# Storing keys and queries of two head groups by blocks, with one score matmul per item, and weighting the first half's attention records on VectorE

## The chip, the cores and the metric

One Trainium2 chip, eight cores, one program on all of them. Each core computes 2048 of the 2 x 8192 tokens of a decoder layer and reads the 2048 tokens before them as a halo. The metric is the device time of the slowest core in microseconds (us), as the median of several runs. Engines are named TensorE (PE, its weight loads PEld), VectorE (DVE), ScalarE (ACT), GpSimd (POOL) and SyncE (SP).

## The reference, cut to what matters

```
xn = rms_norm(h);  proj = xn @ w_in            # u_pool | q | k | v, 512 + 3 * 1536 columns
y_pool = pool_mixer(u_pool)                    # trailing means of 2, 4, 8, 16 tokens
# attention: 3 groups of 4 heads, (window, dilation) = (128, 1), (512, 4), (2048, 16)
# each group: tokens split into `dilation` strided sequences, blocks of 128 queries,
# keys = the block before and the block itself
scores = einsum(q_block, k_two_blocks) / sqrt(128) + bias, masked
out, lse = softmax(scores) @ v_two_blocks      # and its log denominator
alpha = softmax over the 3 groups of lse       # per token and head slot
y_attn = out * alpha
h = h + concat(y_pool, y_attn) @ w_out
h = h + (silu(hn @ w_gate) * (hn @ w_up)) @ w_down
h = h + sigmoid(rms_norm(h) @ w_ple_gate) * (p @ w_ple_proj);  y = rms_norm(h)
```

## The kernel before, in words

The host stores the tokens so that the transposed activations `xa` (128 features x 16 x 2048 tokens) and the halo `tail` can be read by every group. The attention part works through the groups 2, 1, 0 (dilation 16, 4, 1). For each head of groups 1 and 0 there are 9 projections, called fills here: K in five pieces c = 0 to 4 (c = 0 is the halo, 512 columns in group 1 and 128 in group 0) and Q in four. A fill is 16 matmuls of `xa` against one weight piece into one of three PSUM banks (L740), and is then copied to `KT[j % 2]` or `QT[j % 2]` as bf16: by ScalarE where c is even, by VectorE where it is odd (L1086, L1088, L1105, L1108). The tiles are written in the order in which the columns come, so the 128 tokens of one block lie 4 elements apart in group 1 and 16 apart in group 0.

An item is one block of 128 queries of one head; there are 64 in each group, and they run in pairs while the next head is projected. Its steps are S (scores of two items into one bank: queries are the weights, the 256 keys stream; L835 where both key blocks are one access pattern, L838 where each block has its own matmul), BI (bias and row minimum, VectorE, L1630), EX (exponential, ScalarE, L1242), T (transposes of the probabilities, L846, copied by VectorE, L1114), PV (times values, L867, copied by ScalarE, L1118) and a DMA of the record to DRAM. `wait_head` makes S wait until all nine pieces of its head are copied.

While the last head's items run, the pool mixer starts: U fills copied to `uT` (L1131), running sums `Tp` and `pooled` on VectorE (L1648, L1657), a matmul M (L884) copied to `hn` and `mo` (L1146). For each block of 128 tokens of the first half, `mix_block` then loads the record tile `recf` (L1265), computes 12 factors on VectorE (steps FC and FD, L1676 to L1701), and multiplies the 12 x 128 record values by them (step FS). FS of the first half is a GpSimd instruction (L1862), FS of the second half one of VectorE (L1708). The transposes MT (L893) wait for FS, and the output projection W (L759) for them.

All engines follow one list, `ORDER`, sorted by planned times that are written out by hand; each engine takes its own steps from it in that order. GpSimd has besides the issues of all weight loads (`ring`, L1852) in its queue, between the FS steps.

Of the kernel before, what the change touches and what calls it, by code (L numbers as in the profile page):

```python
# [488 lines left out]
def build(counts, final):  # L489
# [25 lines left out]
    with ExitStack() as st:  # L515
        def sig(name):
            return Signal(nc, st, name, counts, final)
# [126 lines left out]

        scaled = [sig("scaled_pool"), sig("scaled_dve")]
        h_in = [[sig(f"h_in{b}_{s}") for s in range(3)] for b in range(8)]
# [47 lines left out]
        def item_keys(i):  # L694

            key = ITEMS[i]
            g = key[0]
            if g == 2:
                _, p, q, hh = key
                qv = Q2[:, hh, q * 128:(q + 1) * 128]  # L700
                kv = [K2[p % 2][:, hh, :].rearrange("p (a b n) -> p a b n", a=2, b=2)[:, :, q, :]]
                vs = [V2[p % 2][:, 2 * a + q, hh * 128:(hh + 1) * 128] for a in range(2)]
                return qv, kv, vs
            _, j, a = key
            K_, Q_ = KT[j % 2], QT[j % 2]
            if g == 1:
                r, n = divmod(a, 4)
                qv = Q_[:, every(r * 512 + n, 128, 4)]
                if n == 0:
                    kv = [K_[:, r * 128:(r + 1) * 128], K_[:, every(512 + r * 512, 128, 4)]]  # L710
                else:
                    kv = [K_[:, 512 + r * 512:1024 + r * 512].rearrange("p (i n) -> p n i", n=4)[:, n - 1:n + 1, :]]
                vs = [V1[:, r * 5 + n + d, j * 128:(j + 1) * 128] for d in range(2)]
                return qv, kv, vs
            m, n = divmod(a, 4)
            tb = 4 * n + m
            prev = None if tb == 0 else (a - 4 if m > 0 else 12 + n - 1)
            qv = Q_[:, every(a, 128, 16)]
            if prev is None:
                kv = [K_[:, 0:128], K_[:, every(128, 128, 16)]]  # L720
            else:
                kv = [K_[:, every(128 + prev, 128, 16)], K_[:, every(128 + a, 128, 16)]]
            vs = [V0[:, 0 if prev is None else 1 + prev, j * 128:(j + 1) * 128], V0[:, 1 + a, j * 128:(j + 1) * 128]]
            return qv, kv, vs

        def wait_head(eng, g, j, what):
# [5 lines left out]
        def tensor_program():  # L732
# [31 lines left out]
            for s in ORDER:  # L764
# [54 lines left out]
                elif k == "S":  # L819
# [11 lines left out]
                    for e in range(2):  # L831
                        qv, kv, _ = item_keys(i + e)
                        dst = psum(s)[:, e * 256:(e + 1) * 256]
                        if len(kv) == 1:
                            inst = nc.tensor.matmul(dst.rearrange("p (a n) -> p a n", a=2), qv, kv[0], start=True, stop=True)  # L835
                        else:
                            for a in range(2):
                                inst = nc.tensor.matmul(dst[:, a * 128:(a + 1) * 128], qv, kv[a], start=True, stop=True)  # L838
                    inst.then_inc(filled.sem, filled.tick(s))
# [201 lines left out]
        def copy_out(eng, is_act, s):  # L1041
# [32 lines left out]
            elif k in ("Q2", "Q"):  # L1074
                if k == "Q2":
                    _, p, hh = s
                    if p >= 1:
                        eng.wait_ge(filled, ("S", even(LAST_ITEM[(2, p - 1)])))
                    dst, src = Q2[:, hh, :], src[:, 0:256]
                else:  # L1080
                    _, g, j, c = s
                    wait_kq(eng, g, j)
                    dst = QT[j % 2][:, (c - 1) * 512:c * 512]
                eng.wait_ge(filled, s)
# [14 lines left out]
            elif k == "K":  # L1099
# [3 lines left out]
                if c == 0:  # L1103
                    n = 512 if g == 1 else 128
                    put(KT[j % 2][:, 0:n], src[:, 0:n]).then_inc(done.sem, done.tick(s))  # L1105
                else:
                    o = 512 if g == 1 else 128
                    put(KT[j % 2][:, o + (c - 1) * 512:o + c * 512], src).then_inc(done.sem, done.tick(s))  # L1108
            elif k == "T":
# [466 lines left out]
        def vector_program():  # L1576
            nc.vector.memset(epst[:], EPS).then_inc(eps_set.sem, eps_set.tick(0))
            for s in ORDER:
# [106 lines left out]
                elif k == "FD":  # L1685
                    _, t, b = s
                    rv = recf[(8 * t + b) % 3]
                    if 8 * t + b > 1:
# [14 lines left out]
                                                         in1=fsum[:].unsqueeze(1).broadcast_to([128, 3, 4]), op=ALU.mult))  # L1703
                elif k == "FS" and s[1] == 1:
                    _, t, b = s
# [107 lines left out]
        def gpsimd_program():  # L1813
# [43 lines left out]
            for i, s in enumerate(ORDER):  # L1857
                if s[0] == "FS" and s[1] == 0:
                    _, t, b = s
                    pool.wait_ge(fac_small, (t, b, "fac"))  # L1860
                    pool.wait_ge(rec_in[(8 * t + b) % 3], (t, b))
                    nc.gpsimd.tensor_tensor(out=recb[(8 * t + b) % 3][:, :, 0:128], in0=recb[(8 * t + b) % 3][:, :, 0:128],  # L1862
                                            in1=ffac[b % 2][:].unsqueeze(2).broadcast_to([128, 12, 128]), op=ALU.mult
                                            ).then_inc(scaled[t].sem, scaled[t].tick((t, b)))
                for n, c in when.get(i, []):
                    load(n, c)
# [227 lines left out]
```

## Time and profile before

| | us |
|---|---|
| median of 3 runs | 3116.22 (3113.8 to 3524.13) |
| profiled execution | 3114.37 |
| its span on the slowest core (core 6) | 3112.5 |
| spans of the eight cores | 3101.4 to 3112.5 |
| TensorE busy | 2995.5 (96%) |
| VectorE, ScalarE, GpSimd busy | 1605.9, 960.9, 223.1 |

Inside the span, group 2 with the norms takes the first 370 us, group 1 runs to about 650 us, group 0 to 804 us, the pool mixer and the mixing of the first half to about 950 us; the feed-forward parts take the rest. A row of a timeline that covers several matmuls shows the start of the first and the end of the last; matmuls overlap at their ends, so what one group costs TensorE is read from the starts of two neighbouring rows.

### The profile page before, as it was taken

The page shows a single profiled execution, that of the slowest core. Times are in us where ns is not written, and L with a number is a line of the kernel's source. Part 1 is how long each engine was busy: PE and PEld are TensorE (multiplying, and loading weights), DVE is VectorE, ACT ScalarE, POOL GpSimd, SP SyncE. Part 2 cuts the span into 40 slices and gives each one's busy share as a digit, 9 for nine tenths or more (in the row PEclk, how much of TensorE's full clock was granted, in tenths as well). Part 3 has the DMA queues.
Part 4 walks back from the last instruction along what each step waited for, and adds up shares of the span by engine and source line. Part 5 has one row for each costly group of instructions (what it writes and reads, how often), then busy time and mean ns, then how long its engine had stood idle before and what let it go on. Part 6 is the DMA issues. An engine that isn't in the chain of part 4 may idle for free.

```text
span 3112.5 us, 43570 instructions; the slowest of 8 cores (3101.4 to 3112.5 us)
## 1 busy us (share of the span) xinstructions
PE 2995.5 (96%) x18064; PEld 1709.8 (55%) x18064; DVE 1605.9 (52%) x2747; ACT 960.9 (31%) x1908; POOL 223.1 (7%) x386
## 2 busy tenths in 40 slices
PE   5999999999978999999999999979999999999998
PEld 3777745555434446647548444435466476475443
DVE  3444312213462557667657554725666576575545
ACT  3555313313441421221221242504221212212334
POOL 0000000000021000000000100000000000001000
PEclk9999999999989999999999999989999999999999
DMA  9333422222245254553553645691545545546442
GB/s 224 111 107 110 85 50 41 36 49 45 37 121 129 48 88 79 92 93 71 98 93 75 116 81 112 187 216 32 89 84 89 91 85 87 91 78 115 93 95 108
DMA packets 102806, 290.21 MB, mean 93 GB/s; under 512 B 35536, under 2 KB 39248, under 8 KB 95568
## 3 DMA queue, kind: packets, MB, share of 16 engines
q0 software_dynamic: 54368, 196.27, 36.6%
q1 hardware_dynamic: 41712, 83.61, 8.2%
q10 hardware_dynamic: 6528, 7.54, 0.9%
q8 instruction: 143, 2.34, 0.3%
q14 instruction: 55, 0.45, 0.1%
HBM read 459.31 MB, written 24.31 MB: 155 GB/s over the span
## 4 chain that ended last, share of the span: by engine, by line
PE 65%; DMA 3%; DVE 3%; ACT 1%; issue 1%; POOL 0%; ACTq 0%; DVEq 0%
PE bank L966 32%; PE bank L759 16%; PE bank L1004 12%; PE bank L740 3%; DMA ring<-wo 2%; DMA ring<-wd 1%; PE bank L901 1%; PE bank L1027 1%; DVE Tp L1648 0%; DMA recf<-rec_d 0%; DVE ff L1438 0%; DVE pooled L1657 0%; ACT hn L1157 0%; ACT xnb L1223 0%; PE bank L838 0%
## 5 line engine op out<-in xcount | busy, mean ns | idle before, releaser
L759 PE MATMUL bank<-ring,hn 128*128 128x512 bf16 x2048 | 468.7, 385 | 31.0 <-DMA ring<-wo 26.3
L740 PE MATMUL bank<-xa,ring 128*128 128x512 bf16 (+1 forms) x2304 | 413.8, 337 | 5.6 <-ACT uT L1131 2.2
L759 PEld LDWEIGHTS bank<-ring,hn 128*128 128x128 bf16 x2048 | 200.9, 99 | 278.5 <-DMA ring<-wo 32.7
L966 PE MATMUL bank<-A,ring 128*128 128x512 bf16 x1344 | 317.5, 379 | 0.0
L740 PEld LDWEIGHTS bank<-xa,ring 128*128 128x128 bf16 x2304 | 224.2, 99 | 162.3 <-issue 13.0
L966 PE MATMUL bank<-hn,ring 128*128 128x512 bf16 x1344 | 303.8, 379 | 0.0
L966 PEld LDWEIGHTS bank<-hn,ring 128*128 128x128 bf16 x1344 | 131.5, 98 | 158.6
L966 PEld LDWEIGHTS bank<-A,ring 128*128 128x128 bf16 x1344 | 131.5, 98 | 158.6
L759 PE MATMUL bank<-ring,xa 128*128 128x512 bf16 x768 | 172.4, 379 | 0.9 <-DVE xa L1061 0.9
L1223 ACT ACTIVATE xnb<-h 128x2048 bf16<-128x2048 f32 x48 | 91.7, 1911 | 260.2 <-DVE h L1740 161.0
L966 PE MATMUL bank<-hn,w4q 128*128 128x512 bf16 x672 | 158.7, 379 | 0.0
L966 PE MATMUL bank<-A,w1q 128*128 128x512 bf16 x672 | 158.7, 379 | 0.0
L966 PE MATMUL bank<-hn,w3q 128*128 128x512 bf16 x672 | 158.7, 379 | 0.0
L1438 DVE TENSOR_TENSOR ff<-sg,t 128x512 bf16<-128x512 f32 x168 | 116.2, 692 | 75.2 <-ACT t L1335 53.9
L1415 DVE TENSOR_TENSOR bank<-bank,t 128x512 f32<-128x512 f32 x84 | 58.7, 699 | 177.9 <-PE bank L966 177.9
L1630 DVE CUSTOM_DVE_ANT_0 tneg<-bank,nb 128x256 f32<-128x256 f32 x128 | 53.0, 419 | 186.9 <-PE bank L835 89.7
L1242 ACT ACTIVATE prob<-tneg,ostf 128x256 bf16<-128x256 f32 x192 | 97.7, 510 | 137.5 <-DVE ostf L1630 135.6
L1004 PE MATMUL bank<-ring,F 128*128 128x256 bf16 x1152 | 133.6, 273 | 0.0
L1457 DVE TENSOR_TENSOR h<-bank,h 128x512 f32<-128x512 f32 x192 | 127.4, 681 | 10.8 <-PE bank L1004 10.7
L1004 PE MATMUL bank<-ring,ff 128*128 128x256 bf16 x1152 | 129.7, 273 | 0.0
L759 PEld LDWEIGHTS bank<-ring,xa 128*128 128x128 bf16 x768 | 89.1, 119 | 69.0 <-ACT xa L1061 1.0
L1322 ACT COPY t<-bank 128x512 f32<-128x512 f32 x84 | 49.1, 585 | 240.9 <-PE bank L966 240.9
(156 smaller groups left out, 4209.4 us busy)
## 6 DMA issues: line engine op xcount, KB each, us to landing
ring<-wg POOLq DMA_DIRECT2D x88, 512.0 KB, 6.6
ring<-wu POOLq DMA_DIRECT2D x88, 512.0 KB, 6.9
ring<-wd POOLq DMA_DIRECT2D x88, 512.0 KB, 6.9
xb<-xs SPq DMA_DIRECT2D x32, 1024.0 KB, 5.0
ring<-wi POOLq DMA_DIRECT2D x40, 512.0 KB, 15.0
ring<-wo POOLq DMA_DIRECT2D x32, 512.0 KB, 9.9
ring<-wl POOLq DMA_DIRECT2D x32, 512.0 KB, 11.2
out<-yb SPq DMA_DIRECT2D x16, 1024.0 KB, 4.1
```

The source lines that it names most:

```text
L740: inst = nc.tensor.matmul(dst, lhs(k), rhs(k), start=(k == 0), stop=(k == KC - 1))
L759: inst = nc.tensor.matmul(dst, lhs(k), slots_n[SLOT[c]][:, kk, :], start=(n == 0 and kk == 0 and not begun), stop=(n == len(cs) - 1 and kk ...
L901: inst = nc.tensor.transpose(bv[:, kk * 128:(kk + 1) * 128], xnb[norm_no(w, b) % 2][:, (8 * hf + kk) * 128:(8 * hf + kk + 1) * 128], ident ...
L966: inst = nc.tensor.matmul(psum(s), w_[:, kk, :], a_[:, kk, :], start=(m in (4, 3) and kk == 0), stop=(m not in (4, 3) and kk == 7), skip_g ...
L1004: inst = nc.tensor.matmul(psum(s)[:, 256 * e:256 * e + 256], a_[:, j, b * 128:(b + 1) * 128], rhs, start=(m in (3, 4) and e == 0 and j == ...
L1223: nc.scalar.activation(xnb[b % 2][:], h[:, b, :], AF.Square, accum_out=sums[:, col:col + 1]).then_inc(squared.sem, squared.tick(s[1:]))
L1242: nc.scalar.activation(prob[i // 2 % 2][:, i % 2 * 256:i % 2 * 256 + 256], tneg[i % 2][:], AF.Exp, bias=ostf[:, i % 8, 64:65], scale=-1.0, ...
L1322: nc.scalar.copy(t21[n % 2][:], psum(P + (2,))).then_inc(parted.sem, parted.tick((q, "c21")))
L1415: nc.vector.tensor_tensor(out=psum(("SA",) + q), in0=psum(P + (3,)), in1=t21[n % 2][:], op=ALU.add).then_inc(seeded.sem, seeded.tick(q))
L1438: nc.vector.tensor_tensor(out=ff[:, fc - PARTS[part][0], s_ * 512:(s_ + 1) * 512], in0=sgq(i), in1=up, op=ALU.mult).then_inc(ff_made.sem, ...
L1457: inst = nc.vector.tensor_tensor(out=view, in0=bank, in1=view, op=ALU.add)
L1630: nc.vector.tensor_tensor_reduce(out=tneg[i % 2][:], in0=psum(("S", even(i)))[:, i % 2 * 256:i % 2 * 256 + 256], in1=nbv, scale=1.0, scala ...
```

## The change

`KT` and `QT` of groups 1 and 0 are stored block by block: the copies out of PSUM take their columns in another order (step of 4 columns in group 1, of 16 in group 0) and write runs of 128 or of 32 elements. The halo copy (c = 0) of group 1 writes four separate blocks. With that, the query block and the two key blocks of every item are contiguous, and S is one matmul of 256 columns per item; there was a matmul for each key block in group 0 and for the first item of every four in group 1. The FS steps of the first half become VectorE instructions, as in the second half, and leave GpSimd's queue.

```diff
@@ -698,30 +698,32 @@
-                kv = [K2[p % 2][:, hh, :].rearrange("p (a b n) -> p a b n", a=2, b=2)[:, :, q, :]]
+                kv = K2[p % 2][:, hh, :].rearrange("p (a b n) -> p a b n", a=2, b=2)[:, :, q, :]
...
             _, j, a = key
             K_, Q_ = KT[j % 2], QT[j % 2]
             if g == 1:
                 r, n = divmod(a, 4)
-                qv = Q_[:, every(r * 512 + n, 128, 4)]
-                if n == 0:
-                    kv = [K_[:, r * 128:(r + 1) * 128], K_[:, every(512 + r * 512, 128, 4)]]
-                else:
-                    kv = [K_[:, 512 + r * 512:1024 + r * 512].rearrange("p (i n) -> p n i", n=4)[:, n - 1:n + 1, :]]
+                qv = Q_[:, a * 128:(a + 1) * 128]
+                kv = K_[:, (5 * r + n) * 128:(5 * r + n + 2) * 128].rearrange("p (a n) -> p a n", a=2)
...
             m, n = divmod(a, 4)
             tb = 4 * n + m
             prev = None if tb == 0 else (a - 4 if m > 0 else 12 + n - 1)
-            qv = Q_[:, every(a, 128, 16)]
-            if prev is None:
-                kv = [K_[:, 0:128], K_[:, every(128, 128, 16)]]
-            else:
-                kv = [K_[:, every(128 + prev, 128, 16)], K_[:, every(128 + a, 128, 16)]]
+            qv = Q_[:, tb * 128:(tb + 1) * 128]
+            kv = K_[:, tb * 128:(tb + 2) * 128].rearrange("p (a n) -> p a n", a=2)
...
+
+        def by_block(kq, g, halo, c, src):
+
+            if g == 1:
+                o = (5 * (c - 1) + 1 if halo else 4 * (c - 1)) * 128
+                return kq[:, o:o + 512].rearrange("p (n i) -> p n i", n=4), src.rearrange("p (i n) -> p n i", n=4)
+            dst = kq[:, 128 * halo:128 * halo + 2048].rearrange("p (b m i) -> p m b i", b=4, m=4)
+            return dst[:, :, :, 32 * (c - 1):32 * c], src.rearrange("p (i m b) -> p m b i", m=4, b=4)
...
@@ -831,11 +833,7 @@
                     for e in range(2):
                         qv, kv, _ = item_keys(i + e)
                         dst = psum(s)[:, e * 256:(e + 1) * 256]
-                        if len(kv) == 1:
-                            inst = nc.tensor.matmul(dst.rearrange("p (a n) -> p a n", a=2), qv, kv[0], start=True, stop=True)
-                        else:
-                            for a in range(2):
-                                inst = nc.tensor.matmul(dst[:, a * 128:(a + 1) * 128], qv, kv[a], start=True, stop=True)
+                        inst = nc.tensor.matmul(dst.rearrange("p (a n) -> p a n", a=2), qv, kv, start=True, stop=True)
...
@@ -1080,7 +1078,7 @@
                 else:
                     _, g, j, c = s
                     wait_kq(eng, g, j)
-                    dst = QT[j % 2][:, (c - 1) * 512:c * 512]
+                    dst, src = by_block(QT[j % 2], g, 0, c, src)
...
@@ -1101,11 +1099,14 @@
                 wait_kq(eng, g, j)
                 eng.wait_ge(filled, s)
                 if c == 0:
-                    n = 512 if g == 1 else 128
-                    put(KT[j % 2][:, 0:n], src[:, 0:n]).then_inc(done.sem, done.tick(s))
+                    if g == 1:
+                        put(KT[j % 2][:].rearrange("p (r x) -> p r x", r=4)[:, :, 0:128], src.rearrange("p (r i) -> p r i", r=4)
+                            ).then_inc(done.sem, done.tick(s))
+                    else:
+                        put(KT[j % 2][:, 0:128], src[:, 0:128]).then_inc(done.sem, done.tick(s))
                 else:
-                    o = 512 if g == 1 else 128
-                    put(KT[j % 2][:, o + (c - 1) * 512:o + c * 512], src).then_inc(done.sem, done.tick(s))
+                    dst, src = by_block(KT[j % 2], g, 1, c, src)
+                    put(dst, src).then_inc(done.sem, done.tick(s))
...
@@ -1701,7 +1702,7 @@
                     small("fac", nc.vector.tensor_tensor(out=ffac[b % 2][:].rearrange("p (g j) -> p g j", g=3),
                                                          in0=fexp[b % 2][:].rearrange("p (g j) -> p g j", g=3),
                                                          in1=fsum[:].unsqueeze(1).broadcast_to([128, 3, 4]), op=ALU.mult))
-                elif k == "FS" and s[1] == 1:
+                elif k == "FS":
                     _, t, b = s
                     dve.wait_ge(fac_small, (t, b, "fac"))
                     dve.wait_ge(rec_in[(8 * t + b) % 3], (t, b))
...
@@ -1855,13 +1856,6 @@
             for n, c in when[-1]:
                 load(n, c)
             for i, s in enumerate(ORDER):
-                if s[0] == "FS" and s[1] == 0:
-                    _, t, b = s
-                    pool.wait_ge(fac_small, (t, b, "fac"))
-                    pool.wait_ge(rec_in[(8 * t + b) % 3], (t, b))
-                    nc.gpsimd.tensor_tensor(out=recb[(8 * t + b) % 3][:, :, 0:128], in0=recb[(8 * t + b) % 3][:, :, 0:128],
-                                            in1=ffac[b % 2][:].unsqueeze(2).broadcast_to([128, 12, 128]), op=ALU.mult
-                                            ).then_inc(scaled[t].sem, scaled[t].tick((t, b)))
                 for n, c in when.get(i, []):
                     load(n, c)
```

TensorE at the first items of group 1 before (KT, QT are the keys and queries of the head; `tail` and `xa` rows are fills, `prob` rows are T):

```order
L740 MATMUL bank<-tail,ring 128x512 x16
L838 MATMUL bank<-KT_93,QT_95 128x128 x2
L835 MATMUL bank<-KT_93,QT_95 128x256
L740 MATMUL bank<-xa,ring 128x512 x16
L835 MATMUL bank<-KT_93,QT_95 128x256 x2
L846 MATMUL bank<-identb,prob_76 128x128 x4
```

and in the change:

```order
L742 MATMUL bank<-tail,ring 128x512 x16
L836 MATMUL bank<-KT_93,QT_95 128x256 x2
L742 MATMUL bank<-xa,ring 128x512 x16
L836 MATMUL bank<-KT_93,QT_95 128x256 x2
L844 MATMUL bank<-identb,prob_76 128x128 x4
```

The two short matmuls and the long one became two long ones; their place between the fills is the same. TensorE in the middle of a head of group 0 before (T, fill, S of the next pair, PV, T):

```order
L846 MATMUL bank<-identb,prob_77 128x128 x4
L740 MATMUL bank<-xa,ring 128x512 x16
L838 MATMUL bank<-KT_93,QT_95 128x128 x4
L867 MATMUL bank<-V_97,probT 128x128 x4
L846 MATMUL bank<-identb,prob_76 128x128 x4
```

and in the change:

```order
L844 MATMUL bank<-identb,prob_77 128x128 x4
L742 MATMUL bank<-xa,ring 128x512 x16
L836 MATMUL bank<-KT_93,QT_95 128x256 x2
L865 MATMUL bank<-V_97,probT 128x128 x4
L844 MATMUL bank<-identb,prob_76 128x128 x4
```

Four matmuls of 128 columns became two of 256. VectorE at the pool mixer's second-to-last channel group, before (from the last factor step FD of block 0 to the first of FC of block 1):

```order
L1701 TENSOR_TENSOR ffac_65<-fexp_62,fsum 128x12
L1648 TENSOR_TENSOR Tp_100<-uT_99 128x514
L1648 TENSOR_TENSOR Tp_101<-Tp_100 128x512
L1657 SCALAR_TENSOR_TENSOR pooled_103<-Tp_101,uT_99 128x512
L1648 TENSOR_TENSOR Tp_100<-uT_99 128x514
L1648 TENSOR_TENSOR Tp_101<-Tp_100 128x512
L1657 SCALAR_TENSOR_TENSOR pooled_104<-Tp_101,uT_99 128x512
L1676 TENSOR_TENSOR fmin<-recf_119 128x4
L1678 TENSOR_TENSOR fmin<-fmin,recf_119 128x4
```

and in the change:

```order
L1702 TENSOR_TENSOR ffac_65<-fexp_62,fsum 128x12
L1649 TENSOR_TENSOR Tp_100<-uT_99 128x514
L1649 TENSOR_TENSOR Tp_101<-Tp_100 128x512
L1658 SCALAR_TENSOR_TENSOR pooled_103<-Tp_101,uT_99 128x512
L1709 TENSOR_TENSOR recf_118<-recf_118,ffac_65 128x12x128
L1649 TENSOR_TENSOR Tp_100<-uT_99 128x514
L1649 TENSOR_TENSOR Tp_101<-Tp_100 128x512
L1658 SCALAR_TENSOR_TENSOR pooled_104<-Tp_101,uT_99 128x512
L1677 TENSOR_TENSOR fmin<-recf_119 128x4
L1679 TENSOR_TENSOR fmin<-fmin,recf_119 128x4
```

The FS step of block 0 stands behind `pooled_103`, one `pooled` tile after the factors; on GpSimd it could begin as soon as the factors were there.

## Rows read from the trace of the kernel before

**Rows 1.** Page, part 1: busy time and share of the span.
```profile
PE 2995.5 (96%) x18064; PEld 1709.8 (55%) x18064; DVE 1605.9 (52%) x2747; ACT 960.9 (31%) x1908; POOL 223.1 (7%) x386
```
**Rows 2.** Waits of PE, 430 to 840 us: us in total, times, longest.
```profile
PE bank L838 <- ACT uT L1123: 2.2, 1, 2.2
PE bank L838 <- ACT KT L1105: 1.5, 2, 0.8
```
**Rows 3.** Timeline of PE, last group: start, us, what, count.
```profile
704.01 1.10 PE L838 MATMUL bank<-KT,QT 128*128 128x128 bf16 x4
704.93 0.41 PE L867 MATMUL bank<-V,probT 128*128 128x128 bf16 x4
...
708.85 1.10 PE L838 MATMUL bank<-KT,QT 128*128 128x128 bf16 x4
```
**Rows 4.** Timeline of PE, middle group.
```profile
503.01 0.33 PE L838 MATMUL bank<-KT,QT 128*128 128x128 bf16 x2
...
503.40 0.40 PE L846 MATMUL bank<-identb,prob 128*128 128x128 bf16 x4
...
507.31 0.62 PE L835 MATMUL bank<-KT,QT 128*128 128x256 bf16 x2
507.75 0.41 PE L846 MATMUL bank<-identb,prob 128*128 128x128 bf16 x4
```
**Rows 5.** Timeline of PE, first group.
```profile
302.85 0.38 PE L835 MATMUL bank<-K,Q 128*128 128x256 bf16 x2
303.07 3.62 PE L759 MATMUL bank<-ring,xa 128*128 128x512 bf16 x16
```
**Rows 6.** Groups of instructions, 430 to 960 us: busy, mean ns, idle before.
```profile
L838 PE MATMUL bank<-KT,QT 128*128 128x128 bf16 x160 | 40.2, 376 | 3.7 <-ACT uT L1123 2.2 <-ACT KT L1105 1.5
L835 PE MATMUL bank<-KT,QT 128*128 128x256 bf16 x48 | 16.4, 402 | 0.0
L1108 DVE CAST KT<-bank 128x512 bf16<-128x512 f32 x16 | 11.0, 688 | 33.2 <-PE bank L740 33.2
L1108 ACT CAST KT<-bank 128x512 bf16<-128x512 f32 x16 | 9.3, 578 | 31.2 <-PE bank L740 31.2
L1146 ACT ACTIVATE hn<-bank,pscale 128x128 bf16<-128x128 f32 x32 | 10.1, 372 | 23.5 <-PE bank L884 23.5
L1105 ACT CAST KT<-bank 128x128 bf16<-128x128 f32 x4 | 1.0, 261 | 1.3 <-PE bank L740 1.3
```
**Rows 7.** Groups of instructions on VectorE, 0 to 430 us.
```profile
L1593 DVE COPY tail<-bank 128x256 bf16<-128x256 bf16 x32 | 13.5, 422 | 57.9 <-ACT H L1061 57.9
L1073 DVE CAST K<-bank 128x256 bf16<-128x256 f32 x32 | 13.4, 420 | 22.3 <-PE bank L740 22.3
```
**Rows 8.** Timeline of ACT and PE at a head's first item.
```profile
680.37 0.60 ACT L1086 ACTIVATE QT<-bank 128x512 bf16<-128x512 f32 x1 [6.31 <-PE bank L740]
682.01 0.94 PE L838 MATMUL bank<-KT,QT 128*128 128x128 bf16 x4
```
**Rows 9.** Timeline of DVE, last items beside the pool mixer.
```profile
843.83 0.70 DVE L1648 TENSOR_TENSOR Tp<-uT 128x526 f32<-128x526 f32 x1
...
847.98 0.42 DVE L1630 CUSTOM_DVE_ANT_0 tneg<-bank,nb 128x256 f32<-128x256 f32 x1 [0.52 <-PE bank L838]
...
849.00 0.70 DVE L1648 TENSOR_TENSOR Tp<-uT 128x526 f32<-128x526 f32 x1
```
**Rows 10.** Timeline of POOL and DVE, mixing of the first half.
```profile
880.38 3.13 POOL L1862 TENSOR_TENSOR recf<-recf,ffac 128x1536 bf16<-128x1536 bf16 x1 [6.22 <-DVE ffac L1701]
880.93 3.12 DVE L1648 TENSOR_TENSOR Tp<-Tp 128x512 f32<-128x512 f32 x1
...
885.54 0.69 DVE L1648 TENSOR_TENSOR Tp<-Tp 128x512 f32<-128x512 f32 x1
```
**Rows 11.** Groups by line: the same weighting in the second half.
```profile
L1708 DVE TENSOR_TENSOR recf<-recf,ffac x8: 1757/1757/1759, 1960.9 to 2028.5; 128x1536 bf16<-128x1536 bf16 x8
```
**Rows 12.** Busy time by stretch: PE, PEld, DVE, ACT, POOL, PEclk, DMA.
```profile
880.00:903.00 23.00, 15.37 (x71) 6.53 (x69) 14.12 (x30) 8.51 (x31) 6.30 (x3) 0.78 0.20 51
```

More of the change, by code:

```diff
@@ L643, in build @@
         fac_small, fac_exp = sig("fac_small"), sig("fac_exp")
-        scaled = [sig("scaled_pool"), sig("scaled_dve")]
+        scaled = [sig("scaled0"), sig("scaled1")]
         h_in = [[sig(f"h_in{b}_{s}") for s in range(3)] for b in range(8)]
```

## The prediction

> **What bounds the kernel now.** I read the engine table first. TensorE is busy for 2995.5 us of the span, VectorE for about half and GpSimd for 7% [rows 1]. So a change counts by what it takes from TensorE's own work, and by waits of TensorE that it shortens or adds. The waits come next: while groups 1 and 0 run (430 to 840 us) TensorE waits ahead of S for 2.2 and 1.5 us in all [rows 2]. In this stretch every microsecond that S takes is a microsecond of the kernel. Then the timeline of TensorE, read from start to start, since the ends overlap. In group 0 one pair of items takes 704.93 - 704.01 = 0.92 us for four matmuls of 128 columns, and the whole period from S to S is 4.84 us [rows 3]. In group 2, whose items already are one matmul each over long runs, the pair takes 303.07 - 302.85 = 0.22 us [rows 5]. In group 1 a pair takes 0.39 us where its first item has two short matmuls, and 0.44 us where both items have one of 256 columns with a step of 4 elements [rows 4]. That last number tells what is paid for: it is the same instruction, with the same columns, as the 0.22 us of group 2, and twice as long. The price is the step between elements, not the number of matmuls.
>
> **Part 1: S.** After the change every pair reads contiguous queries and keys, so I take the 0.22 us of [rows 5] for all. Counts: 160 short and 48 long matmuls [rows 6]. Group 0 has 32 pairs of four short ones, group 1 has 16 pairs of two short and one long (32 + 16) and 16 pairs of two long ones (32).
> - Group 0: 32 x (0.92 - 0.22) = 22.4 us.
> - Group 1: 16 x (0.39 - 0.22) + 16 x (0.44 - 0.22) = 2.7 + 3.5 = 6.2 us.
>
> Together 28.6 us of TensorE's time, on the path. Nothing but the time of S changes in TensorE's order.
>
> **Where part of it does not come through.** The last head's items run beside the pool mixer. There VectorE's period is 849.00 - 843.83 = 5.17 us, and in it VectorE waits only 0.52 us, for S [rows 9]. An S that is 0.70 us shorter gives 0.52 there, and the pool mixer is late next. Three such periods lose 0.2 to 0.3 each: 0.8 us lost. As a bound, if the whole last head (8 pairs, 5.6 us) went into such waits, 5.6 would be lost.
>
> **Part 2: the copies out of PSUM.** 64 copies of 512 columns (eight per head, half of them on each engine) now read PSUM with a step of 4 or 16 columns; four more, the halo copies of group 1, only write to four places, which I cost at nothing. Before, they take 0.688 us on VectorE and 0.578 on ScalarE [rows 6]. No row has just this form. For VectorE the nearest is the `tail` copy, which reads PSUM with a step of four elements: 0.422 us for 256 columns, against 0.420 for a plain copy of 256 [rows 7]. So the low bound is no cost; I take it. For ScalarE the nearest is the copy behind M, which reads PSUM with a step of 16 or 4 columns in short runs: 0.372 us for 128 columns, against 0.261 for a plain one [rows 6]. That is 0.11 more for 128, so at most 0.44 for 512, or 1.02 us a copy; part of it may be the scale operand. What hides it: a bank is filled again only after two more fills, each 16 matmuls in 4.84 - 0.92 - 0.44 = 3.5 us (0.44 for PV and T at 0.22 each), so some 7 us. The other cover is that S comes one fill after the last copy. In group 0 that fill is the short halo one: the last Q copy ends at 680.97 and S starts at 682.01 [rows 8], 1.04 us of cover. A copy longer by 0.44 stays under it. At the last head the cover is gone: S waits 2.2 us for ScalarE there [rows 2], so one copy's 0.44 lies on the path. I take 0.5 us in all, with bounds 0 and 3.
>
> The Trainium skill ("Vector Engine (DVE) Microarchitecture Reference", section 5.2) says that a port of VectorE keeps its full rate only in runs of at least two adjacent words, and gives up to about 2.5 ns for a column that steps alone. That speaks against the change: an estimate from it is 512 x 2.5 ns, about 1.4 us a copy. The `tail` row has bf16 elements at a step of four and shows nothing of it; no row has a step of 16 words. If it held on both engines the sum would be some 1 to 3 us smaller, since 1.4 us is still far under the cover of the banks.
>
> **Part 3: FS.** Eight GpSimd instructions of about 3.1 us go, eight of VectorE come at 1.757 us, the duration of the same operation in the second half [rows 11]. VectorE is on the path there, as the pool mixer's sums feed M. But it pays for the GpSimd ones already: at 880.93 a `Tp` sum takes 3.12 us where the same sum takes 0.69 at 885.54; it begins inside GpSimd's instruction of 880.38 to 883.51 and ends just behind it [rows 10]. Four sums of VectorE are stretched so, each by 2.43 us. (The Trainium skill, "SBUF — State Buffer", calls this an exclusive lock of the port pair that the two engines share; by this rule, the trace agrees.) In exchange, four FS lie between sums: 4 x (2.43 - 1.76) = 2.7 us gained. The other four stand where VectorE waits anyway. Bounds: 9.7 us (4 x 2.43), where each FS falls behind the sum that M waits for, and a loss of 7.0 (4 x 1.76), where the sums stayed stretched for another reason. GpSimd's queue gets shorter; the weight loads behind FS wait for TensorE in the trace, so I give them nothing.
>
> **Sum.** 28.6 - 0.8 - 0.5 + 2.7 = 30.0 us. The profiled execution took 3114.4 us, so it becomes 3084.4. The median of the runs is 1.9 us above the profiled one: 3086 us, about 1% faster. A measurement of this kernel can tell about 2%, 62 us, from no change, so this counts as the same.
>
> **The rivals.**
> - *The step costs nothing; the number of matmuls is paid.* Then group 0 keeps half of 0.92 and group 1 saves next to nothing: 14.7 + 0.8, with the other terms 17 us, giving 3099. Against it: four 128-column matmuls of PV take 0.22 together. 4%.
> - *The clock comes back.* From 880 to 903 us the granted clock has a mean of 0.78 [rows 12], so it is at the lower level for 0.44 of the time; the next 22 us read much the same. It falls after short waits of TensorE. If the waits shrink enough that it does not fall, half of 45 x 0.44 = 20 us comes back: 10 more, giving 3076. For it: the four stretched sums make those waits. Against it: copies of M and `uT` on ScalarE end some of them, and stay. 12%.
> - *VectorE becomes the bound of the mixing stretch.* The low bounds of part 3 and of the last head: 28.6 - 5.6 - 0.5 - 7.0 = 15.5, giving 3101. For it: VectorE waits little there [rows 9]. Against it: the 3.12 us row. 5%.
> - *Slower: the stepped copies hold the banks.* A bank must be empty after 7 us. A copy of more than 7 us puts its excess on TensorE, 64 times; the gain of 30 is used up at 7.5 us, and at 8.7 the kernel stands at 3086 + 64 x 1.7 = 3195, slower by over 2%. It needs over ten times the present duration, where the nearest row shows 1.4 times. 2%.
> - *The layout does not bring the short S* (the weight load or the write of the bank sets the 0.44): 1%, time unchanged at 3116, less the 2.7 of part 3.
>
> My forecast has 76%.
>
> **How the numbers follow.** The time is the likeliest case, 3086. The range holds the forecast with its bounds, and the clock case: the high end is the forecast with 3 us for the copies, and with the last head and FS giving nothing (28.6 - 5.6 - 3 = 20, so 3096), plus 2 us, which is how far the fastest and the middle run of before lie apart: 3098. The low end is 28.6 + 9.7 without losses (3078), and half of the clock case's 10 on top: 3073. Faster by over 2% would need twice my sum: 2%. Slower by over 2%: the bank rival and what I do not see, 3%. Within 2%: 95%.
>
> **What would show each step.** All S matmuls of groups 1 and 0 at 256 columns and about 273 ns, 0.22 us from start to start of a pair, and a period of about 4.1 us in group 0. The copies to KT and QT at 0.69 and 0.58 to 1.0 us; at 1.4 the skill's rule holds for PSUM. No VectorE sum of 3.12 us from 870 to 920, eight FS rows of 1.76 us, no GpSimd arithmetic. The start of the output projection some 30 us earlier, and everything behind it unchanged. I am wrong if S stays at 0.4 us a pair, if TensorE waits ahead of S for KT or QT at every head, or if the gain at 800 us is lost again before 1000 us.

## The result: about 1.1% faster, 35 us where 30 were forecast

The changed kernel stands at 0.9888 of the kernel before, with a 95% interval of 0.987 to 0.9906; by 2% this is the same. The profiled run took 3080.5 us (span 3078.7), another run 3077.1; before it was 3112.2 to 3116.2. Of the runs of this kernel about half fell into the slower state in which one die shows a lower clock, and the plain median of all of them, 3246.59, says only that. In a second series on another occasion the same kernel gave 0.988 (0.9858 to 0.9901). So the gain is 35 to 37 us (0.9888 and 0.988 of 3115), the forecast was 30.

The page of the changed kernel, part 1 and the busy groups of lines that answer to [rows 1, 6] (count | busy us, mean ns | idle before):

```profile
PE 2961.7 (96%) x17984; PEld 1694.0 (55%) x17984; DVE 1609.4 (52%) x2755; ACT 962.2 (31%) x1908; POOL 199.3 (6%) x378
```

```profile
L836 PE MATMUL bank<-KT,QT 128*128 128x256 bf16 x128 | 24.4, 273 | 3.7 <-ACT uT L1124 2.2 <-ACT QT L1084 1.5
L1709 DVE TENSOR_TENSOR recf<-recf,ffac 128x1536 bf16<-128x1536 bf16 x8 | 14.0, 1754 | 0.1
...
L1086 DVE TENSOR_SCALAR QT<-bank 128x512 bf16<-128x512 f32 x16 | 11.0, 689 | 32.6 <-PE bank L742 32.6
L1109 DVE CAST KT<-bank 128x512 bf16<-128x512 f32 x16 | 11.0, 688 | 31.5 <-PE bank L742 31.5
L1084 ACT ACTIVATE QT<-bank 128x512 bf16<-128x512 f32 x16 | 9.4, 587 | 30.6 <-PE bank L742 30.6
L1109 ACT CAST KT<-bank 128x512 bf16<-128x512 f32 x16 | 9.3, 580 | 30.4 <-PE bank L742 30.4
```

S is one matmul of 273 ns per item. The stepped copies of KT take what the plain ones took in [rows 6]: 688 ns on VectorE, 580 (578 before) on ScalarE. The waits ahead of S, 2.2 and 1.5 us, are those of [rows 2] to the tenth. The timeline of TensorE in the last group (start, us, what), against [rows 3]:

```profile
699.78 0.38 PE L836 MATMUL bank<-KT,QT 128*128 128x256 bf16 x2
700.00 0.39 PE L865 MATMUL bank<-V,probT 128*128 128x128 bf16 x4
700.22 0.39 PE L844 MATMUL bank<-identb,prob 128*128 128x128 bf16 x4
700.44 3.62 PE L742 MATMUL bank<-xa,ring 128*128 128x512 bf16 x16
703.90 0.38 PE L836 MATMUL bank<-KT,QT 128*128 128x256 bf16 x2
```

A pair takes 0.22 us and a period 4.12; it was 0.92 and 4.84. And VectorE in the mixing of the first half, against [rows 10]:

```profile
852.36 0.69 DVE L1649 TENSOR_TENSOR Tp<-Tp 128x512 f32<-128x512 f32 x1
853.08 0.69 DVE L1658 SCALAR_TENSOR_TENSOR pooled<-Tp,uT 128x512 bf16<-128x512 f32 x1
853.69 1.75 DVE L1709 TENSOR_TENSOR recf<-recf,ffac 128x1536 bf16<-128x1536 bf16 x1
855.36 0.69 DVE L1649 TENSOR_TENSOR Tp<-uT 128x514 f32<-128x514 f32 x1
```

No sum is stretched to 3.12 us any more.

**Where the time went, by stages.** To compare kernels to a microsecond I read, on each of the eight cores of a profiled execution, the start of the first S of group 1, of the first K fill of group 0, of the first U fill of the pool mixer, of the last PV, of the last MT of the first half and of the first feed-forward matmul. The table has the median over the cores of each stage's length, the time from the first mark to the last (difference of the medians), and what the granted clock costs: in each stage its length times (1 - PEclk), mean of the cores, summed. The last column is an upper measure, since a low clock costs nothing while TensorE waits.

| kernel | group 1 | group 0 | last head | mixing | to feed-forward | all | clock |
|---|---|---|---|---|---|---|---|
| before | 176.4 | 153.9 | 56.4 | 84.6 | 104.1 | 575.6 | 22.0 |
| changed | 169.7 | 135.3 | 49.6 | 80.0 | 103.7 | 538.1 | 13.8 |
| changed, 2nd series | 169.7 | 135.3 | 50.2 | 79.0 | 103.3 | 538.5 | 14.6 |
| layout alone | 169.7 | 135.3 | 49.0 | 82.9 | 103.8 | 540.7 | 14.8 |
| FS alone | 176.4 | 152.3 | 56.5 | 81.2 | 105.3 | 573.3 | 21.7 |
| two per item | 169.8 | 135.4 | 49.6 | 77.6 | 103.3 | 537.4 | 14.5 |
| keys alone | 169.7 | 135.4 | 49.2 | 78.9 | 103.5 | 537.1 | 13.4 |
| queries alone | 176.4 | 152.5 | 55.4 | 80.0 | 103.2 | 568.9 | 18.8 |
| copies twice | 169.7 | 138.1 | 52.3 | 77.7 | 103.3 | 541.9 | 16.7 |
| copies five times | 183.6 | 149.3 | 52.4 | 77.7 | 103.7 | 569.1 | 24.1 |
| long contiguous S | 176.7 | 151.0 | 53.5 | 80.4 | 105.8 | 567.5 | 16.3 |
| FS early | 169.7 | 135.3 | 48.8 | 80.6 | 103.8 | 539.4 | 13.1 |
| FS late | 169.7 | 135.3 | 49.7 | 83.4 | 103.9 | 543.3 | 15.7 |
| FS in thirds | 169.7 | 135.3 | 49.5 | 80.4 | 103.6 | 540.7 | 15.1 |

Group 1 repeats to 0.1 us in kernels with the same S and the same copies. So does group 0 on cores whose clock does not fall in it; on a core where it falls (7 of 8 in the kernel before, 3 of 8 in FS alone) group 0 takes 153.9 us instead of 152.3. The mixing stage moves by some 3 us between kernels that should be alike in it (77.6 to 80.6). From the last mark to the end it is 2058 to 2062 us in all kernels. The column "all" is uncertain by 1 to 2 us: taken on each core from its first mark to its last, the medians are 575.1 for before, 538.4 and 538.2 for the changed kernel, 541.4 for the layout alone, 572.8 for FS alone, 538.1 for FS early, 541.3 for FS late and 539.3 for FS in thirds. Where a run below is compared with "the changed kernel" from mark to mark, that is 538.3, the mean of its two executions.

### The profile page after: what moved, and what is told of

Its sections match the earlier page's. It is cut to its first block, busy times and chain, and to the rows that moved or that the text cites. A ratio compares the mean times of both kernels' runs of the same rounds, so it can differ in the third digit from the quotient of the medians.

```text
span 3078.7 us, 43401 instructions; the slowest of 8 cores (3063.2 to 3078.7 us)
## 1 busy us (share of the span) xinstructions
PE 2961.7 (96%) x17984; PEld 1694.0 (55%) x17984; DVE 1609.4 (52%) x2755; ACT 962.2 (31%) x1908; POOL 199.3 (6%) x378
## 4 chain that ended last, share of the span: by engine, by line
PE 67%; DMA 3%; DVE 2%; ACT 1%; issue 1%; POOL 0%; ACTq 0%; DVEq 0%
PE bank L964 32%; PE bank L761 16%; PE bank L1002 14%; PE bank L742 3%; DMA ring<-wo 2%; PE bank L899 1%; DMA recf<-rec_d 1%; PE bank L1025 1%; DMA ring<-wd 0%; DVE Tp L1649 0%; DVE ff L1439 0%; ACT xnb L1224 0%; PE bank L891 0%; ACT hn L1158 0%; DVE xnb L1731 0%
## 5 line engine op out<-in xcount | busy, mean ns | idle before, releaser
L742 PE MATMUL bank<-xa,ring 128*128 128x512 bf16 (+1 forms) x2304 | 407.4, 334 | 5.5 <-ACT uT L1132 3.8
L1458 DVE TENSOR_TENSOR h<-bank,h 128x512 f32<-128x512 f32 x192 | 127.8, 684 | 10.8 <-PE bank L1002 10.7
```

The source lines that it names most:

```text
L742: inst = nc.tensor.matmul(dst, lhs(k), rhs(k), start=(k == 0), stop=(k == KC - 1))
L1458: inst = nc.vector.tensor_tensor(out=view, in0=bank, in1=view, op=ALU.add)
```

## The experiments

**The base again.**

> The changed kernel again, on the chip of the other runs of this series, as their base. All theories: 0.988 to 0.990 of the kernel before, about 35 us less.

Measured: 0.988 (0.9858 to 0.9901), stages as above. The series can be compared.

**Layout alone.** FS of the first half goes back to GpSimd.

```diff
-                elif k == "FS":
+                elif k == "FS" and s[1] == 1:
...
+                if s[0] == "FS" and s[1] == 0:
+                    nc.gpsimd.tensor_tensor(...)   # as before the change
```

> The block layout and the single score matmul alone; FS of the first half stays on GpSimd. Theory (S pays for the step between elements, FS is worth little): the shift at the first UH fill is the same 25 us as with both parts, at the last PV 30 to 31, and the whole gain is 30 to 33 us; the four VectorE rows of 3.12 us are back, and the stretch from the last PV to the last MT is 84 us, as before. Rival (the mixing stretch is held by ScalarE and by the record loads, not by GpSimd): the same total as with both parts, 35 us.

Measured: 3082.8 and 3084.2 us beside 3113.4 to 3120.1 of before in the same series; 540.7 us from mark to mark, 34.9 less than before and 2.2 more than the changed kernel in the second series. The four 3.12 us rows are back, as in this timeline of its VectorE:

```profile
849.37 3.12 DVE L1649 TENSOR_TENSOR Tp<-Tp 128x512 f32<-128x512 f32 x1
857.79 3.12 DVE L1649 TENSOR_TENSOR Tp<-Tp 128x512 f32<-128x512 f32 x1
875.95 3.12 DVE L1658 SCALAR_TENSOR_TENSOR pooled<-Tp,uT 128x512 bf16<-128x512 f32 x1
888.17 3.12 DVE L1658 SCALAR_TENSOR_TENSOR pooled<-Tp,uT 128x512 bf16<-128x512 f32 x1
```

The rival, that the whole gain is there without FS, is out by 2.2 us, which is no more than the mixing stage moves by itself. By the times the two runs lie 3 to 5 us above the 3079.2 and 3079.6 of the changed kernel in the same series, which speaks against the rival too. But the layout alone gives 34.9, more than the 30 to 33 that I expected (by the times some 33), and the mixing stage, where no S runs, is 82.9 against 84.6.

**FS alone.** The converse, on the kernel of before.

```diff
-                elif k == "FS" and s[1] == 1:
+                elif k == "FS":
...
-                if s[0] == "FS" and s[1] == 0:     # and the GpSimd instruction under it
```

> FS of the first half on VectorE alone; keys and queries stored as before, with the stepped score matmuls. Theory: no 3.12 us rows of VectorE, nothing changes before 860 us, the last MT comes 3 to 5 us earlier, total 3 to 6 us less. Rival (it was the layout that brought all of it): 0 us. Rival that FS on VectorE costs: 0 to 7 us more.

Measured: 0.9994 (0.998 to 1.0008); 573.3 from mark to mark, 2.3 less. The mixing stage is 3.4 us shorter and the next one 1.2 longer, so part of it is given back before the feed-forward. With the run before, two sides give 2.2 to 2.3 us (2.3 and 3.2 taken core by core), each from one profiled execution. By the time alone it can't be told from nothing.

**Two matmuls per item, contiguous.**

```diff
-                        inst = nc.tensor.matmul(dst..., qv, kv, start=True, stop=True)
...                                                # group 2 as it was
+                            for a in range(2):
+                                inst = nc.tensor.matmul(dst[:, a * 128:(a + 1) * 128], qv, kv[:, a, :], start=True, stop=True)
```

> As the changed kernel, but each item of groups 1 and 0 has a score matmul for each key block again (128 contiguous columns each, 256 in all). Theory (the step is paid for, not the number): a pair takes 0.22 to 0.25 us from start to start and the total is within 1 us of the changed kernel. Rival (the number of matmuls is paid): a pair takes 0.46 us and the total is 15 us more than the changed kernel.

Measured: 0.9885 (0.9864 to 0.9906), 537.4 us. Its TensorE in the last group:

```profile
700.67 0.39 PE L840 MATMUL bank<-KT,QT 128*128 128x128 bf16 x4
700.89 0.39 PE L869 MATMUL bank<-V,probT 128*128 128x128 bf16 x4
```

Four matmuls of 128 columns take 0.22 us, as two of 256. The "one score matmul per item" of the change is worth nothing; the layout is all of it. The first rival of the prediction falls.

**Keys by blocks, queries as before.**

```diff
-                qv = Q_[:, a * 128:(a + 1) * 128]
+                qv = Q_[:, every(r * 512 + n, 128, 4)]
...
-            qv = Q_[:, tb * 128:(tb + 1) * 128]
+            qv = Q_[:, every(a, 128, 16)]
...
-                    dst, src = by_block(QT[j % 2], g, 0, c, src)
+                    dst = QT[j % 2][:, (c - 1) * 512:c * 512]
```

> As the changed kernel, but only the keys are stored by blocks; the queries stay in the order of their columns, so the weight load of S has a step of 4 or 16 elements and the stream of 256 keys is contiguous. Theory A (what costs is the step of the streamed operand; weight loads lie beside the stream of the matmul before): a pair takes 0.22 to 0.30 us, total within 3 us of the changed kernel. Theory B (the stepped weight load is what costs): a pair of the last group takes 0.5 us or more, and the total is 10 to 20 us more than the changed kernel.

Measured: 0.9903 (0.9872 to 0.9933), 537.1 us: as the changed kernel. The instructions of its S (ns: min/median/max):

```profile
L836 PEld LDWEIGHTS bank<-KT,QT x128: 111/129/166, 472.9 to 817.6; 128*128 128x128 bf16 x128
L836 PE MATMUL bank<-KT,QT x128: 270/273/306, 473.1 to 817.7; 128*128 128x256 bf16 x128
```

The stepped weight load takes 129 ns in the median, where the plain one of the changed kernel takes 98, and the longer load does not show in the time. The stream is at its 273 ns.

**Queries by blocks, keys as before.** FS on VectorE.

```diff
-                qv = Q_[:, every(r * 512 + n, 128, 4)]
+                qv = Q_[:, a * 128:(a + 1) * 128]
...
-            qv = Q_[:, every(a, 128, 16)]
+            qv = Q_[:, tb * 128:(tb + 1) * 128]
...                                                # Q copied by blocks, FS as in the change
```

> Only the queries are stored by blocks (plain weight loads); the keys stay in the order of their columns, with the score matmuls of before; FS on VectorE. Theory A: a pair of the last group still takes 0.85 to 0.92 us, the clock falls in the item stretches as before, total 1 to 4 us less than the kernel before. Theory B: a pair takes 0.5 us or less, total 15 us less.

Measured: 3107.8 us in one run, beside 3107.4 to 3116.5 of before. A pair takes 0.91 us and group 1 lasts 176.4 us, as before. Theory A holds from both sides: the step of the streamed keys is what costs. (From mark to mark it is 6.7 us less than before, more than FS explains; all but 1.4 of it lies in the last three stages, where kernels vary.)

**The copies twice, and five times.** Each stepped copy of K and Q is repeated, each repeat waiting for the one before it. The cut shows the copies of K; those of Q are repeated alike.

```diff
+                    for x in range(1):             # range(4) in the second kernel
+                        put(dst, src).then_inc(again[is_act].sem, again[is_act].tick((s, x)))
+                        eng.wait_ge(again[is_act], (s, x))
                     put(dst, src).then_inc(done.sem, done.tick(s))
```

> As the changed kernel, but every stepped copy of K and Q out of PSUM is done twice, so it takes 1.25 us on ScalarE and 1.45 on VectorE: what the copies would cost if the step made them twice as long. Theory (the banks and the fill ahead of S cover it): S waits 0.7 us more at the last head and some 0.3 us at the other heads of the last group; total 0 to 2 us more than the changed kernel. Rival (copies are on the path): 64 times 0.6, 38 us more.

> The same with each stepped copy done five times, 3.2 us on ScalarE and 3.7 on VectorE. Theory: a bank has some 7 us, so the ring still hides them, but S waits at the start of each head of the last group (3.2 less the cover of 1.0, four times, with the other copies behind it), and the exponentials stand behind copies: 10 to 30 us more than the changed kernel. If the banks were the limit already at this length: over 60 us more.

Measured: twice, 0.9906 (0.9889 to 0.9924), 541.9 us, 3.6 more than the changed kernel: nothing in group 1, 2.8 in group 0 and 2 to 3 at the last head, some of it less afterwards. That is more than my 0 to 2, and far from 38. Five times, 569.1 us, 31 more, just above the 10 to 30 expected: 13.9 in group 1 and 14.0 in group 0. That is one run, of 3109.7 us. TensorE's waits for it between 400 and 850 us:

```profile
PE bank L837 <- ACT QT L1094: 11.5, 5, 3.9
PE bank L837 <- ACT uT L1137: 5.3, 1, 5.3
PE bank L845 <- ACT prob L1256: 3.9, 5, 1.0
PE bank L837 <- ACT KT L1116: 3.9, 1, 3.9
```

L837 is S: it waits for copies, up to 3.9 us at a time at the start of a head, and for 5.3 at the last head, where it was 2.2. No fill waits for a bank in this stretch. So copies of 3 us do not hold the banks, and what they cost comes through S and the exponentials. At 3.2 to 3.7 us a copy 31 us of the gain are used up, where I had put 7.5 us by way of the banks.

**Contiguous S as long as before.** This parts the length of S from the clock.

```diff
-                        inst = nc.tensor.matmul(dst..., qv, kv, start=True, stop=True)
+                        for _ in range({2: 1, 1: 2, 0: 4}[ITEMS[i][0]]):
+                            inst = nc.tensor.matmul(dst..., qv, kv, start=True, stop=True)
```

> As the changed kernel, but each contiguous score matmul is issued four times in group 0 and twice in group 1, into the same bank, so that S is as long as before (0.88 and 0.44 us a pair) though nothing is read with a step. It parts the length of S from the granted clock. Theory (the clock falls between 640 and 945 us because keys were streamed with a step; some 7 us of the gain are the clock): the clock costs about 14 us in the kernel as in the changed one, and the total is 24 to 28 us more than the changed kernel, so 8 to 12 less than before. Rival (the clock follows the length of the stages, or there was no clock term and S cost more than I read): the clock costs 20 to 22 us as before, and the total is within 3 us of the kernel before.

Measured: 0.9973 (0.9963 to 0.9984), so 8 us less than before by the times and 8.1 from mark to mark; 29.2 more than the changed kernel. Its S in the last group takes 701.39 - 700.52 = 0.87 us:

```profile
700.52 1.04 PE L837 MATMUL bank<-KT,QT 128*128 128x256 bf16 x8
701.39 0.39 PE L866 MATMUL bank<-V,probT 128*128 128x128 bf16 x4
```

The clock in stretches up to and past the start of the pool mixer, of the kernel before and of this one (after the busy times: PEclk, DMA share, GB/s):

```profile
764.00:804.00 40.00, 39.89 (x217) 21.05 (x218) 10.86 (x39) 12.02 (x39) 1.04 (x2) 0.96 0.21 38
804.00:835.00 31.00, 28.50 (x181) 15.31 (x179) 9.29 (x33) 12.12 (x45) 0.55 (x2) 0.89 0.30 48
```

```profile
764.00:801.00 37.00, 36.32 (x238) 20.97 (x239) 10.86 (x39) 12.60 (x41) 0.53 (x1) 1.00 0.24 47
801.00:835.00 34.00, 29.60 (x222) 17.97 (x220) 11.83 (x41) 13.30 (x50) 1.06 (x2) 0.95 0.25 44
```

At nearly the same times, with TensorE nearly as busy, the granted clock on these two cores is 1.00 and 0.95 instead of 0.96 and 0.89. The waits ahead of S are the same in both kernels. Here are those of this one from 640 to 810 us, to be held against [rows 2]:

```profile
PE bank L837 <- ACT uT L1125: 2.2, 1, 2.2
PE bank L837 <- ACT KT L1107: 1.5, 2, 0.8
```

The fall itself can be seen at a head's first S, in the kernel before and in this one:

```profile
764.11 0.97 PE L838 MATMUL bank<-KT,QT 128*128 128x128 bf16 x4 [0.76 <-ACT KT L1105]
...
765.36 5.30 PE L740 MATMUL bank<-xa,ring 128*128 128x512 bf16 x16
```

```profile
764.68 1.03 PE L837 MATMUL bank<-KT,QT 128*128 128x256 bf16 x8 [0.77 <-ACT KT L1107]
...
766.00 3.62 PE L742 MATMUL bank<-xa,ring 128*128 128x512 bf16 x16
```

After the same wait the fill takes 5.30 us in the one and 3.62 in the other. So in group 0 it is not the wait alone after which the clock falls.

How much of the 8.1 us is that? 2.2 are FS, 1.3 are the 0.92 that were 0.88 (32 pairs), and some 4.6 are left, against 5.7 us less clock cost (22.0 to 16.3). But one kernel with stepped keys comes as far: queries alone, with S at 0.91, lies only 1.4 us above this one, at 568.9. Only the two stages in which S of group 0 runs part the kernels clearly. Group 0 and the last head together take 210.3, 208.8 and 207.9 us with stepped keys (before, FS alone, queries alone) and 204.5 here; 1.3 of that is the shorter S, so 2 to 4.5 us are left, and the clock costs 5.2 to 6.2 us in them with stepped keys and 1.7 here. The theory holds in its direction, its size (7 us) is not shown, and the rival (within 3 us of before) falls. One thing more differs: contiguous S of this length is eight matmuls of 256 columns a pair, where the stepped one is four of 128. No run parts the step from the number of columns that TensorE streams in the same time.

**FS early, FS late.** The planned place of the eight FS steps, 1.0 us earlier and 2.1 us later.

```diff
-    at(f + fd + (1.1 if t == 0 else 0.1), "FS", t, b)
+    at(f + fd + 0.1, "FS", t, b)                       # early
+    at(f + fd + (3.2 if t == 0 else 0.1), "FS", t, b)  # late
```

> As the changed kernel, but FS of the first half stands directly behind its factors, ahead of the next sum of the pool mixer. Theory (VectorE's sums are on the path at M, FS only at MT): the sums of the last two channel groups come up to 1.76 us later, MT earlier; total 0 to 4 us more than the changed kernel. Rival (MT's wait for FS is on the path): 1 to 3 us less.

> FS of the first half 2.1 us later in the plan, between the first factors of the next block and the last ones, where VectorE waits for ScalarE. Theory: the sum that M waits for no longer stands behind FS, 1 to 3 us less than the changed kernel. Rival: MT comes later by as much, 0 to 2 us more.

Measured: early 0.9882 (0.9864 to 0.9899), as the changed kernel, which does not part theory and rival; late 0.9897 (0.9879 to 0.9915), and 5.0 us more from mark to mark (3.0 core by core). The late runs are 3080.3 to 3083.5 us, the early ones on the same chip 3075.8 to 3078.3. My theory for the late place fell. TensorE's waits from 780 to 960 us, of the late kernel:

```profile
PE bank L891 <- DVE recf L1709: 8.0, 2, 4.4
...
PE bank L882 <- DVE pooled L1658: 2.8, 2, 1.7
```

and of the changed kernel:

```profile
PE bank L882 <- DVE pooled L1658: 7.1, 3, 3.7
...
PE bank L891 <- DVE recf L1709: 0.9, 1, 0.9
```

The wait of M (L882) for the sums goes down by 4.3, as I had it, but MT (L891) now waits 8.0 us for FS, where it waited 0.9. So FS must not come late; its place in the change is as good as the early one.

**FS on GpSimd in thirds.** The layout with three GpSimd instructions of four heads for each FS.

```diff
+                    for x in range(3):
+                        nc.gpsimd.tensor_tensor(out=recb[...][:, 4 * x:4 * x + 4, 0:128], in0=..., in1=..., op=ALU.mult)
```

> As the kernel with the layout alone, but FS on GpSimd is three instructions of four heads each. Theory (an instruction of GpSimd keeps VectorE's two-input sums out for as long as it lasts): the four rows of 3.12 us become rows of at most 1.9 us, since one third takes some 1.1 us, though more than one sum of a group may be held. Rival (the stretch comes from something else): the rows of 3.12 us stay.

Measured: 3076.3 and 3079.1 us, and 540.7 from mark to mark. Its VectorE and its GpSimd at the same time:

```profile
849.61 0.69 DVE L1649 TENSOR_TENSOR Tp<-uT 128x514 f32<-128x514 f32 x1
850.33 1.41 DVE L1649 TENSOR_TENSOR Tp<-Tp 128x512 f32<-128x512 f32 x1
851.77 1.41 DVE L1658 SCALAR_TENSOR_TENSOR pooled<-Tp,uT 128x512 bf16<-128x512 f32 x1
853.22 1.42 DVE L1649 TENSOR_TENSOR Tp<-uT 128x514 f32<-128x514 f32 x1
854.67 0.69 DVE L1649 TENSOR_TENSOR Tp<-Tp 128x512 f32<-128x512 f32 x1
```

```profile
849.78 4.31 POOL L1864 TENSOR_TENSOR recf<-recf,ffac 128x512 bf16<-128x512 bf16 x3 [6.23 <-DVE ffac L1702]
...
870.20 3.03 POOL L1864 TENSOR_TENSOR recf<-recf,ffac 128x512 bf16<-128x512 bf16 x3
```

No row of 3.12 us is left. Three sums are held instead, for 0.72 us each (1.41 - 0.69), and GpSimd's three instructions take 4.31 us together where three undisturbed ones take 3.03. Each engine waits for the other's instruction to end, in turn: 2.16 us lost on VectorE instead of 2.43. Over the whole stretch VectorE is held for 9.2 us (6.6 on seven sums and two short steps behind a sum, 2.7 on four small steps of the factors) against 9.7 on four sums before. An instruction is held as long as one instruction of GpSimd lasts, which settles what stretched the rows.

What it costs the kernel is less clear. VectorE loses nearly as much as in the layout alone, but the mixing stage takes 80.4 us and not 82.9, and from mark to mark the kernel is at 540.7 by the medians of the marks and at 539.3 core by core (layout alone: 540.7 and 541.4). Its two runs are as fast as the changed kernel.

## Why the prediction was right, point by point

- **What bounds the kernel.** Right: S was on the path in groups 1 and 0, and every microsecond of it came through.
- **Part 1, 28.6 us.** Right. Group 1 gained 6.7 (forecast 6.2), group 0 up to the pool mixer 18.6 (24 pairs, 16.8), of which up to 1.6 are the clock. Putting S's length back gave 29.2. The reading that the step costs and not the number of matmuls is shown (two per item); that it is the streamed keys and not the weights I had left open, and it is shown now (keys alone, queries alone).
- **The last head, 0.8 us lost.** About right in size, loosely worked: 0.70 - 0.52 is 0.18 a period, so three of them make 0.5 and not 0.8. The long contiguous S adds 8 x 0.66 = 5.3 us of work there and lengthens the stage by 3.6, so 1.7 us lie under VectorE's period. The clock costs about 1 us less in that kernel's last head, so the loss is between 0.7 and 1.7.
- **Part 2, 0.5 us.** Too high. The copies cost nothing more at a step of 16 columns, on either engine, and the wait at the last head stayed at 2.2 us. The nearest row for ScalarE, the copy behind M, misled: its extra 0.11 us does not come with a step of 4 or 16 in the copies of K and Q. Copies twice as long cost 3.6 us, so my upper end of 3, for a stretch of 1.8 times, was fair. By the rule of the Trainium skill ("Vector Engine (DVE) Microarchitecture Reference", section 5.2), which is measured on SBUF, an estimate is 1.4 us a copy. They take 0.69 with PSUM as the source, and the measurement decides.
- **Part 3, 2.7 us.** The rows bear out the mechanism: the four held sums are gone, and the thirds show that an instruction of VectorE is held as long as one of GpSimd lasts. (The eight GpSimd instructions took 2.96 us on average, not 3.1; the sum does not use that.) The size, 2.2 to 2.3 us after 1 us given back ahead of the feed-forward, is near the forecast, but it comes from one execution on each side and is less than the mixing stage moves by itself; by the times, FS alone is 0.9994 (0.998 to 1.0008). The agreement may be luck.
- **The step that failed is the one that is missing from the sum: the clock.** I put it at nothing and gave it to a rival, at 10 us and 12%, by way of shorter waits of TensorE. What came beyond the sum is some 5 to 7 us, and in group 0 and at the last head the clock gave part of it by another way: the waits ahead of S did not shrink at all, yet with contiguous keys the clock no longer falls in group 0 (PEclk 1.00 on all eight cores in the nine profiled executions with contiguous keys and copies of the usual length; with stepped keys it fell on 7, 3 and 4 of eight cores in the three), and less at the last head. With the copies repeated, whose waits ahead of S are longer, it falls in group 0 again although the keys are contiguous (on 6 of 8 cores with copies twice, on all with copies five times), so waits count too. By the long contiguous S this is worth 2 to 4.5 us. The rest of the difference between 30 and 35 to 37 is not assigned by any run. The measured 3077 to 3080 lie in the range because its low end had room for part of the clock rival.
- **What stays open.** In the mixing stage, where no S runs, the clock's cost also went down, from 10.8 us to between 5.7 and 7.3 in most kernels with contiguous keys, but it was 8.9 and 8.7 in two of them (long contiguous S, FS late), as near to the 9.0 of a kernel with stepped keys (queries alone). I have no run that tells why, nor how much of that stage's clock cost is paid while TensorE works. Nor does a run tell whether the clock in group 0 follows the step of the keys or the columns streamed in the same time.
- **The numbers.** 3086 against 3077 to 3080, inside the range of 3073 to 3098; within 2%, as given 95%. The rival that came nearest by its time is the clock (3076, 12%), though not by its way. The slower rival (banks held by the copies) needed copies of over 7 us; they stayed at 0.69.

No version tried here beats the changed kernel by what can be measured. The simplest one that is as fast stores only the keys by blocks.

## What to carry to other kernels

Read a matmul's price from start to start and compare it with the same form elsewhere in the trace: here a streamed operand with a step showed as the same instruction at twice (step of 4) to four times (step of 16) the pitch, while a stepped weight load or a split into shorter matmuls cost nothing. Put the reordering into the copy out of PSUM, which took steps of 4 and 16 columns at the plain rate. When TensorE's work gets denser, look for the clock term before you sum up, and where GpSimd computes beside VectorE, count what its instructions hold up and not only what they take.

## What the runs showed that I had not expected

- With the same waits ahead of S and S nearly as long, the granted clock around the start of the pool mixer was 0.96 and 0.89 with stepped keys and 1.00 and 0.95 with contiguous ones, on one core of each kernel. In group 0 it fell on 14 of 24 cores with stepped keys and on none of 72 with contiguous keys and the usual copies.
- Copies out of PSUM with a step of 4 or 16 float32 columns ran at the plain rate: 688 ns on VectorE and 580 to 587 on ScalarE for 512 columns.
- Cutting a GpSimd instruction that holds VectorE into thirds freed little of VectorE: the two engines alternate, each held for the other's instruction, for 9.2 us in all where it was 9.7. The kernel was nonetheless as fast as the changed one, and no run tells why.
